# Half of z's projections move from the delta rule to the convolutions of the state space model

### What is the reference?

```python
(z_s, xbc, dt_s, qkv, z_d, b_d, a_d, gate_s, gate_d) = jnp.split(u @ w_in[l], split_points, axis=-1)
y_s = mamba2_branch(z_s, xbc, dt_s, ...)      # z_s: 2048 columns, xbc: 3072
y_d = deltanet_branch(qkv, z_d, b_d, a_d, ...) # qkv: 3072, z_d: 1024
...
# mamba2_branch
xbc = jax.nn.silu(causal_depthwise_conv(xbc, conv_w, conv_b))
...
y = ssd_chunked(xs, dt, a, Bm, Cm) + xs.astype(f32) * d_skip.astype(f32)[:, None]
yg = (y.reshape(b, S, SSM_INNER) * jax.nn.silu(z.astype(f32)))
...
# deltanet_branch
qkv = jax.nn.silu(causal_depthwise_conv(qkv, conv_w))
...
o = gated_delta_rule_chunked(q, k, v, g, beta)
```

### What does the change do?

`mix_z` keeps the first four of z's eight projections. The other four join `mix_b`, sorted among its twelve convolutions one to three, as `mix_a` does it, and their silu is made there directly (kind "silu" in place of "late"). The number of pieces per pass of the chain becomes a function of the pass: 1, 0, 1, 0, ... in the delta rule, and 2 as before in the state space model. In `act_late` the round number is taken when the silu is made, not ahead of the gap, as two sources of silus now take turns.

```diff
@@ -435,9 +435,9 @@
         w = io["w_in"]
         p.run(f"mix_a{l}", [p.unit(w, l, None, ND, x, "small", (l,), k.small_dve, "raw", (COL_DT, COL_B))]
               + mixed(w, l, (COL_QKV, DCONV, "dn_cw", k.qkv), (COL_ZD, DH * DK, "silu", k.zd)))
-        p.run(f"mix_z{l}", plain(w, l, COL_Z, SI, "late", k.z))
-        p.run(f"mix_b{l}", [p.unit(w, l, COL_XBC + 256 * i, ND, x, "ssm_cw", (2 * i, k.xbc), k.silu_act, "out")
-                            for i in range(SCONV // 256)])
+        p.run(f"mix_z{l}", plain(w, l, COL_Z, SI // 2, "late", k.z))
+        p.run(f"mix_b{l}", mixed(w, l, (COL_XBC, SCONV, "ssm_cw", k.xbc),
+                                 (COL_Z + SI // 2, SI // 2, "silu", k.z[:, SI // 256:, :])))
         p.run(f"mix_c{l}", plain(w, l, COL_GS, 2 * D, "late", k.gates))
         p.run(f"branch_s{l}", branch(io["ssm_w_branch"], l, SI // P, ys, "s"))
         p.run(f"branch_d{l}", branch(io["dn_w_branch"], l, DH, yd, "d"))
@@ -569,8 +569,8 @@
     left = stream()
     for _ in range(4 * lead):
         next(left)
-    for _ in chain:
-        for _ in range(pieces):
+    for i, _ in enumerate(chain):
+        for _ in range(pieces(i)):
             next(left, None)
     for _ in left:
         pass
@@ -581,8 +581,8 @@
     for b in range(first, first + lead):
         block(b)
     due, b = 0, first + lead
-    for _ in chain:
-        due += pieces
+    for i, _ in enumerate(chain):
+        due += pieces(i)
         while b < last and 4 * (b - first - lead) < due:
             block(b)
             b += 1
@@ -1021,10 +1021,11 @@
 
     for b in range(*k.stage[name]):
         if k.blocks[b].stop:
-            u, n = k.units[k.blocks[b].unit], w.round("unit")
+            u = k.units[k.blocks[b].unit]
             a = flat(dst[:, u.arg[0]:u.arg[0] + 2, :])
             for _ in range(gap):
                 yield
+            n = w.round("unit")
             k.nc.scalar.wait_ge(k.unit_dve.sem, k.unit_dve.on(u.rnd, "out"))
             k.nc.scalar.activation(a, a, fn).then_inc(k.unit_act.sem, k.unit_act.one(n, "out"))
 
@@ -1823,9 +1824,9 @@
 def pe_mixer1(k, w, l, n):
     pe_stream(k, w, f"mix_a{l}", ready_x(k, n), {1: pe_pre(k, n)})
     w.settle()
-    pe_beside(k, w, f"mix_z{l}", passes(delta_heads, pe_delta, k, l), 2, 1)
+    pe_beside(k, w, f"mix_z{l}", passes(delta_heads, pe_delta, k, l), 2, lambda i: 1 - i % 2)
     pe_stream(k, w, f"mix_b{l}")
-    pe_beside(k, w, f"mix_c{l}", ssm_groups(pe_ssm, pe_tail, k, l), 2, 2)
+    pe_beside(k, w, f"mix_c{l}", ssm_groups(pe_ssm, pe_tail, k, l), 2, lambda i: 2)
     pe_stream(k, w, f"branch_s{l}", lambda c: (k.tail_dve, SG * l + c // 4, "lo"))
     pe_stream(k, w, f"branch_d{l}")
     pe_stream(k, w, f"mix_out{l}", lambda c: (k.merge_dve, l, f"lo{c // 2}"))
@@ -1836,13 +1837,13 @@
     act_stream(k, w, f"mix_a{l}")
     w.settle()
     k.nc.scalar.preload_act_table_set(LN_EXP)
-    act_beside(k, w, f"mix_z{l}", passes(delta_heads, act_delta, k, l), 2, 1)
+    act_beside(k, w, f"mix_z{l}", passes(delta_heads, act_delta, k, l), 2, lambda i: 1 - i % 2)
     for g in range(2):
         act_rows_in(k, l, g)
     act_stream(k, w, f"mix_b{l}", act_late(k, w, f"mix_z{l}", k.z, FN.Silu, 2))
     w.settle()
     k.nc.scalar.preload_act_table_set(LN_EXP)
-    act_beside(k, w, f"mix_c{l}", ssm_groups(act_ssm, act_tail, k, l), 2, 2)
+    act_beside(k, w, f"mix_c{l}", ssm_groups(act_ssm, act_tail, k, l), 2, lambda i: 2)
     act_stream(k, w, f"branch_s{l}", act_late(k, w, f"mix_c{l}", k.gates, FN.Sigmoid, 1))
     for part in ("branch_d", "mix_out"):
         act_stream(k, w, f"{part}{l}")
@@ -1854,10 +1855,10 @@
     w.settle()
     dve_rows(k, l)
     k.nc.vector.wait_ge(k.rows_out, 16 * (l + 1))
-    dve_beside(k, w, f"mix_z{l}", passes(delta_heads, dve_delta, k, l), 2, 1)
+    dve_beside(k, w, f"mix_z{l}", passes(delta_heads, dve_delta, k, l), 2, lambda i: 1 - i % 2)
     dve_stream(k, w, f"mix_b{l}")
     w.settle()
-    dve_beside(k, w, f"mix_c{l}", ssm_groups(dve_ssm, dve_tail, k, l), 2, 2)
+    dve_beside(k, w, f"mix_c{l}", ssm_groups(dve_ssm, dve_tail, k, l), 2, lambda i: 2)
     for part in ("branch_s", "branch_d", "mix_out"):
         dve_stream(k, w, f"{part}{l}")
 
```

### What does the profiler show before the change?

The page is one execution under the profiler, slowest core; times in us unless marked ns, Lnnn a source line. Parts: engine busy times, 40 slices in busy tenths (PEclk is TensorE's granted clock), DMA queues, the critical chain, the costliest instruction groups (busy, mean ns, idle before and its releaser), DMA issues.

```text
span 2718.7 us, 50247 instructions
## 1 busy us (share of the span) xinstructions
PE 2443.4 (90%) x21276; PEld 2349.3 (86%) x21276; DVE 1651.6 (61%) x2550; ACT 1279.7 (47%) x1876; POOL 316.0 (12%) x174
## 2 busy tenths in 40 slices
PE   8998898876999999998988779999868899867998
PEld 8998887876999999998878669999857899856997
DVE  6655555576676566556555766765554775554774
ACT  5446523543454454465235434544433664434663
POOL 0003211320000000032113100000000340000430
PEclk9999999987999999999999889999986999976998
DMA  6655511442556555555115415666521455412563
GB/s 207 189 187 161 163 48 48 155 132 71 173 183 187 186 187 187 182 176 156 54 43 161 133 63 179 194 194 195 158 70 41 155 187 186 133 54 62 171 192 119
DMA packets 393883, 388.93 MB, mean 143 GB/s; under 512 B 25446, under 2 KB 390972, under 8 KB 392380
## 3 DMA queue, kind: packets, MB, share of 16 engines
q1 hardware_dynamic: 390128, 371.45, 43.9%
q10 hardware_dynamic: 3532, 14.28, 1.5%
HBM read 384.46 MB, written 1.17 MB: 142 GB/s over the span
## 4 chain that ended last, share of the span: by engine, by line
PE 74%; DVE 15%; ACT 7%; issue 3%; DMA 1%; POOL 0%; ACTq 0%; DVEq 0%; SPq 0%
PE psum L718 21%; PE psum L719 20%; PE psum L720 20%; DVE w_lo L532 3%; ACT w_hi L523 3%; PE psum L1227 2%; DVE psum L965 2%; DVE ssm_w L1666 1%; PE psum L1233 1%; ACT psum L944 1%; PE psum L2368 1%; DVE pad L953 1%; PE psum L1587 1%; PE psum L2342 1%; PE psum L2347 1%
## 5 line engine op out<-in xcount | busy, mean ns | idle before, releaser
L718 PE MATMUL psum<-x_hi,w_hi 128*128 128x256 f32 (+1 forms) x3936 | 1137.9, 289 | 71.5 <-DVE w_lo L532 33.4
L532 DVE TENSOR_TENSOR w_lo<-raw,w_hi 128x1024 fp32r<-128x1024 f32 (+1 forms) x618 | 738.7, 1204 | 628.7 <-ACT w_hi L523 626.5
L719 PE MATMUL psum<-x_lo,w_hi 128*128 128x256 f32 (+1 forms) x3936 | 1114.0, 283 | 0.0
L720 PE MATMUL psum<-x_hi,w_lo 128*128 128x256 f32 (+1 forms) x3936 | 1113.2, 283 | 0.0
L523 ACT CAST w_hi<-raw 128x1024 fp32r<-128x1024 f32 (+1 forms) x720 | 722.9, 1025 | 347.2 <-PE psum L720 317.8
L718 PEld LDWEIGHTS psum<-x_hi,w_hi 128*128 128x128 f32 (+1 forms) x3936 | 759.4, 193 | 89.5 <-issue 40.6
L720 PEld LDWEIGHTS psum<-x_hi,w_lo 128*128 128x128 f32 (+1 forms) x3936 | 758.0, 193 | 0.4
L719 PEld LDWEIGHTS psum<-x_lo,w_hi 128*128 128x128 f32 (+1 forms) x3936 | 756.0, 192 | 2.0
L532 POOL TENSOR_TENSOR w_lo<-raw,w_hi 128x1024 fp32r<-128x1024 f32 x102 | 252.9, 2480 | 1866.5 <-ACT w_hi L523 1866.5
L718 PE MATMUL psum<-hid_hi,w_hi 128*128 128x256 f32 x1056 | 294.5, 279 | 0.8 <-DVE hid_lo L2542 0.8
L719 PE MATMUL psum<-hid_lo,w_hi 128*128 128x256 f32 x1056 | 294.3, 279 | 0.0
(11 more groups left out here) (319 smaller groups left out, 3042.1 us busy)
## 6 DMA issues: line engine op xcount, KB each, us to landing
raw<-in_w_in SPq DMA_DIRECT2D x448, 256.0 KB, 3.0
raw<-in_ffn_w_in SPq DMA_DIRECT2D x352, 256.0 KB, 3.2
raw<-in_ffn_w_out SPq DMA_DIRECT2D x176, 256.0 KB, 3.1
raw<-in_w_up SPq DMA_DIRECT2D x176, 256.0 KB, 3.1
raw<-in_w_down SPq DMA_DIRECT2D x88, 256.0 KB, 3.0
raw<-in_ssm_w_branch SPq DMA_DIRECT2D x64, 256.0 KB, 3.2
ssm_spread<-row_scratch ACTq DMA_DIRECT2D x8, 1024.0 KB, 4.6
raw<-in_dn_w_branch SPq DMA_DIRECT2D x32, 256.0 KB, 2.8
```

The source lines that it names most:

```text
L532: eng.tensor_tensor(k.lo[b % RING][:, 0:n], k.raw[b % RING][:, 0:n], k.hi[b % RING][:, 0:n].bitcast(F32), ALU.subtract).then_inc(k.lo_made ...
L718: nc.tensor.matmul(out, wh, xh, start=start, stop=False, skip_group_check=True)
L719: nc.tensor.matmul(out, wh, xl, start=False, stop=False, skip_group_check=True)
L720: return nc.tensor.matmul(out, wl, xh, start=False, stop=stop, skip_group_check=True)
```

### How fast was the old version?

| | us |
|---|---|
| median of three runs (lowest, highest) | 2713.88 (2710.05, 2717.25) |
| the profiled execution's own time | 2720.03 |
| its span | 2718.7 |
| PE busy in the span | 2443.4 (90%) |
| DVE busy | 1651.6 (61%) |
| ACT busy | 1279.7 (47%) |
| POOL busy | 316.0 (12%) |
| z's scaled copies on DVE (L1045), 16 of them, each | 0.68 |
| z's silus on ACT (L1029), 16 of them, each | 0.62 |

### Faster or slower?

Change in run time: -0.78%.

The changed kernel takes 2690.75 us, median of four runs (2687.98 to 2691.07), beside 2711.97 us of the kernel before in the same comparison (2706.17 to 2717.25). The ratio is 0.9922, 95% interval 0.9902 to 0.9941: 21 us, or 0.8%, faster. The profiled execution has a span of 2686.5 us at a mean granted clock of 0.938, the same as before.

What follows compares the result with a forecast made beforehand. TensorE was taken to bound two long stretches of the delta rule, 51.4 and 51.9 us. Per layer 10 us of cost less 19 us of gain, times 2 layers, gave -18 us: 2696 us, range 2679 to 2709.

Steps and rivals of the forecast that it cites:

- The delta rule gives 19 us per layer: Delta rule: 24 of 32 removed pieces lie in TensorE-bound stretches, 0.89 us each, 21 us, less 2 us: 19 us per layer.
- What a piece had covered costs 0.15 us at some ten places: Delta rule: latencies that a removed piece had hidden show again, 0.15 us for some ten pieces, 2 us charged.
- Pieces in the waiting stretches cost nothing: Delta rule: the other eight removed pieces fall where the chain waits for ScalarE and VectorE; no gain counted for them.
- `mix_b` takes 10 us back: State space model's convolutions: twelve projections last about 81 us, sixteen mixed ones 91 us; cost 10 us per layer.
- TensorE didn't bound `mix_b` before the change: Convolution stage: a loop of VectorE's and ScalarE's steps repeats every 6.94 us per projection, while 48 matmuls need less.
- The strongest way to the other side: Convolutions keep 6.4 to 6.9 us, z adds 24 us per layer, delta rule gives 16 us: 2730 us; chance of slower 0.07.

### Why was the prediction right?

Forecast were 2696 us (2679 to 2709) and -18 us; measured were 2690.75 us and -21 us. The main cause of the outcome is that TensorE, whose order holds z's pieces between the small steps of the delta rule, bounds a stretch of about 52 us there for each of a layer's two pairs of heads, so that every piece taken out of them is time off the end. With the changed kernel's pieces all put into the stretches where the chain waits for other engines, the two bound stretches of the first layer took 72.2 us in place of the 104.4 us before the change, 0.80 us for each of 40 pieces, and the kernel took 2663.67 us, where the changed kernel would have taken 2687 us on that chip. Of the 20.0 us that the first layer's delta rule lost, `mix_b` took 11.2 us back.

- **The delta rule gives 19 us per layer.** Right in the sum (20.0 and 21.1 us), but that it came so near is luck: two errors cancelled. The forecast counted 24 pieces at 0.89 us in the bound stretches, less 2 us for what a piece had covered, and nothing elsewhere. The count is right: the matmuls fell by 60 and 84, 24 pieces. But the bound stretches fell by only 6.9 + 9.9 = 16.8 us, and the waiting stretch between the two by another 3.6 us in the first layer (30.4 to 26.8 us) and 4.4 us in the second; beginning and end of the stage make up the remaining 0.3 us of the first layer, the other way. A piece alone was priced a little high, 0.89 us where 0.80 to 0.83 us were found; and the loss told next took 3.4 us inside the bound stretches, where 2 us had been charged.
- **What a piece had covered costs 0.15 us at some ten places.** The wrong size, at the wrong places. Behind the steps of the solve it is 0.07 us (2.01 to 2.08 us, while a pair of passes went from 4.89 to 4.06 us). The cost sat at one place that I hadn't priced: the sum over the output's squares, once for each pair of heads. Without the piece ahead of it TensorE waits 0.88 us for ScalarE's square and then, in this trace, runs its eight matmuls at a granted clock of 0.50, in 3.58 us in place of 1.99 us: 2.5 us each, 5 us per layer. The wait came every time, the fall of the clock in other traces only at some places. With two pieces moved to just these places, both were gone, and the delta rule took 139.8 us in place of 144.6 us.
- **Pieces in the waiting stretches cost nothing.** Not quite. Taking five of ten out of the stretch between the pairs of heads shortened it by 3.6 us. The chain there runs through ScalarE and VectorE, and in the kernel before it passes two splits of weight blocks, of which the changed kernel's chain has none: 2.5 us less up to the next pair's first matmuls and 1.3 us less behind them, with 0.2 us more for these matmuls. Yet with twelve pieces at its beginning, and ScalarE's cast for the first split made ahead of the logarithms, it took 24.5 us. So what costs there is less the piece than where its block's split stands in the order of ScalarE and VectorE.
- **`mix_b` takes 10 us back.** Right: 11.2 and 11.3 us. The two lengths were each forecast short (81 and 91 us, measured 87.4 and 98.7 us); only their difference enters the sum. Sixteen projections were to run at the pace of the mixed stage ahead of the delta rule, 5.58 us; three convolutions and one projection of z took 22.57 us, 5.64 us each.
- **TensorE didn't bound `mix_b` before the change.** Right. It was idle for 16.2 of 87.4 us; 21.5 us more of work left it idle for 5.9 of 98.6 us. With the four projections left out altogether the stage took 85.2 us and the kernel 2662.03 us, so they cost 13.5 us there, for 21.5 us of TensorE's time.
- **The projections of z are cheap because they stand among the convolutions.** This I held when I planned the runs, and it fell. With the same four projections behind the twelve convolutions, the stage took 99.4 us in place of 98.7 us and the kernel 2691.09 us, where 2707 us were expected and the changed kernel would have taken 2687 us on that chip. A convolution repeats every 6.41 us in either order. Mixed, a projection of z adds 3.3 us to a group of three; behind them, they fill the 12.3 us at the stage's end in which TensorE was busy for 6.7 us.
- **The strongest way to the other side** (the loop stays at 6.4 to 6.9 us, z's projections come on top at full length, the delta rule gives 16 us) had one part true: the loop stayed at 6.41 us. But z's projections came at 3.3 us, not at 6 us, and the delta rule gave 20.0 us.

### What carries over to other kernels?

Filler work on an engine that runs in order costs its full length wherever that engine is what the chain goes through, and little where the chain waits for others, if the other engines' share of that work stays off the chain too: so spread it by where the engine waits, pass by pass, not evenly (24 pieces in other passes of the same chain were worth another 24 us). Before taking filler out, look at what stood behind each piece: most places lost 0.07 us, one in each pair of heads lost 0.9 to 2.5 us. A stage with idle time in it, in its loop or at its end, takes independent work at a discount: 21.5 us of TensorE's time cost 13.5 us here, in a stage where TensorE had been idle for 16.2 us. That idle time is the most that the discount can be, not what it will be.

### What did the runs show of the hardware?

Around a wait of only 0.88 us TensorE's granted clock fell to 0.50, its lower level of 1.2 GHz, though not every time. In the kernel without the four projections the same wait of 0.88 us came four times; here are two of them, the first and the second of the first layer, in the timeline:

```profile
382.32 1.99 PE L1315 MATMUL psum<-tmp,ones 128*128 128x256 f32 x8 [0.88 <-ACT tmp L1392]
```

```profile
449.74 3.55 PE L1315 MATMUL psum<-tmp,ones 128*128 128x256 f32 x8 [0.88 <-ACT tmp L1392]
```

The windows over them show the granted clock at 1.00 and 0.58:

```profile
382.20:384.50 2.30, 2.18 (x11) 1.97 (x12) 0.00 (x0) 1.42 (x4) 0.00 (x0) 1.00 0.64 211
450.00:453.50 3.50, 3.50 (x12) 2.85 (x13) 0.00 (x0) 1.07 (x3) 0.00 (x0) 0.58 0.00 0
```

What the engine did ahead of both is nearly alike: a run of small matmuls of 64 and 128 columns, then the wait. Ahead of the first, which stayed at the full clock, six matmuls of a piece stand in that run; but the changed kernel has them there too, and its clock fell at that place. In the four traces that have this wait (the changed kernel, the one without the four projections, the one with them behind, the one with its pieces in the waiting stretches) it comes sixteen times, always 0.88 or 0.89 us long; ten times the eight matmuls then span 3.4 to 3.7 us, six times 1.99 us. Where a piece covers the wait, at the four places of the kernel before and the four of the one with two pieces moved, the matmuls span 1.99 us every time. The changed kernel has four slow ones and the one without the projections one, with the same instructions in the delta rule. So the price of such a wait is either 0.9 us or about 2.5 us, and a single trace may show either. The Trainium skill, "TensorE: Matmul & The Clock Gate", section "What's actually happening", says that the gate's timing doesn't follow the kernel and that cold stretches vary from run to run of one kernel. Four slow places in one trace and one in another, with the same instructions in the delta rule, agree with it; two executions of one kernel weren't compared here.

A longer idle time ended at the lower clock too: the sixteen matmuls over the squares of q and k, behind 6.47 us of idle time in the kernel before, spanned 5.60 us (granted clock 0.50 in their first 3.67 us), where two groups of eight behind waits of 0.55 and 0.42 us took 1.99 us each.
